# Squaring the decay on GpSimd in place of a second exponential, in the first two tiles of a hybrid layer

**Profile.** The page is one execution under the profiler, slowest core; times in us unless marked ns, Lnnn a source line. Parts: engine busy times, 40 slices in busy tenths (PEclk is TensorE's granted clock), DMA queues, the critical chain, the costliest instruction groups (busy, mean ns, idle before and its releaser), DMA issues.

```text
span 2073.6 us, 34614 instructions; the slowest of 8 cores (2064.5 to 2073.6 us)
## 1 busy us (share of the span) xinstructions
PE 2041.6 (98%) x10690; PEld 1012.4 (49%) x10690; DVE 1190.3 (57%) x1815; ACT 913.3 (44%) x1541; POOL 401.5 (19%) x816
## 2 busy tenths in 40 slices
PE   8999999999999999999999999999999999999998
PEld 3444444444444444444454455445565555455554
DVE  5889388525784267733665168624872687335243
ACT  5588476124651256412761157314742473133111
POOL 4323343112220122101210032002200321121000
PEclk9999999999999999999999999999999999999999
DMA  9965789997389865676655476447666746775662
GB/s 204 187 160 92 193 182 220 192 230 238 128 198 215 224 228 147 178 205 214 210 183 164 149 260 210 156 154 239 213 217 211 242 147 206 228 255 183 198 203 82
DMA packets 113671, 401.42 MB, mean 194 GB/s; under 512 B 14089, under 2 KB 14097, under 8 KB 113490
## 3 DMA queue, kind: packets, MB, share of 16 engines
q1 hardware_dynamic: 96786, 340.43, 49.7%
q0 software_dynamic: 16272, 57.68, 17.4%
q10 hardware_dynamic: 432, 1.09, 0.2%
HBM read 403.26 MB, written 53.54 MB: 220 GB/s over the span
## 4 chain that ended last, share of the span: by engine, by line
PE 93%; DMA 3%; ACT 1%; DVE 1%; issue 1%; POOL 0%; SPq 0%; DVEq 0%; ACTq 0%; POOLq 0%
PE ps L789 64%; PE ps L1385 14%; PE ps L1283 5%; PE ps L1079 5%; DMA xin<-xp 2%; PE ps L970 1%; PE ps L685 1%; PE ps L1398 1%; PE ps L1142 1%; DVE xcf L952 1%; DMA wring<-wall 1%; DMA x<-xp 1%; ACT ffT L679 0%; DVE xcf L948 0%; ACT ffT L1239 0%
## 5 line engine op out<-in xcount | busy, mean ns | idle before, releaser
L789 PE MATMUL ps<-xnT,wring 128*128 128x512 bf16 (+2 forms) x5696 | 1154.3, 359 | 4.1 <-ACT xnT L874 1.0
L789 PEld LDWEIGHTS ps<-xnT,wring 128*128 128x128 bf16 x5696 | 553.5, 98 | 551.0 <-issue 14.4
L1385 PE MATMUL ps<-wring,ffT 128*128 128x512 bf16 x1364 | 296.0, 379 | 0.0
L1364 ACT ACTIVATE sgt<-ps 128x512 f32<-128x512 f32 (+2 forms) x198 | 109.4, 555 | 409.1 <-PE ps L789 377.7
L1368 DVE SCALAR_TENSOR_TENSOR sgt<-sgt,ps 128x512 f32<-128x512 f32 (+2 forms) x198 | 125.3, 633 | 194.1 <-PE ps L789 191.8
L1385 PEld LDWEIGHTS ps<-wring,ffT 128*128 128x128 bf16 x1364 | 133.4, 98 | 160.8 <-issue 0.5
L952 DVE SCALAR_TENSOR_TENSOR xcf<-xa,vecs_sb,xcf 128x512 f32<-128x512 f32 (+2 forms) x240 | 164.9, 687 | 26.3 <-DVE xcf L952 0.9
L1370 DVE SCALAR_TENSOR_TENSOR ffT<-sgt,ps 128x512 bf16<-128x512 f32 (+2 forms) x198 | 125.9, 636 | 40.4 <-PE ps L789 36.5
L657 POOL TENSOR_SCALAR stats<-stats 128x1 f32<-128x1 f32 (+1 forms) x132 | 37.5, 284 | 460.1 <-ACT ffT L670 372.4
L501 POOL DMA_DIRECT2D wring<-wall x113 | 62.9, 557 | 319.7 <-PE ps L789 206.8
L1408 ACT ACTIVATE sgt<-ps 128x512 f32<-128x512 f32 x66 | 38.6, 594 | 194.5 <-PE ps L1385 182.8
(11 more groups left out here) (167 smaller groups left out, 2102.7 us busy)
## 6 DMA issues: line engine op xcount, KB each, us to landing
wring<-wsc SPq DMA_DIRECT2D x473, 512.0 KB, 4.5
wring<-wall POOLq DMA_DIRECT2D x107, 512.0 KB, 11.0
wsc<-wring SPq DMA_DIRECT2D x68, 512.0 KB, 8.7
x<-xp SPq DMA_DIRECT2D x31, 512.0 KB, 7.2
yp<-x SPq DMA_DIRECT2D x29, 512.0 KB, 6.9
xin<-xp SPq DMA_DIRECT2D x28, 512.0 KB, 6.5
wring<-wsc SPq DMA_DIRECT2D x12, 256.0 KB, 3.0
wring<-wall POOLq DMA_DIRECT2D x6, 256.0 KB, 6.8
```

The costliest lines, as they stand in the source:

```text
L789: mm(lambda e, k=k: e.matmul(ps[:, b, 0:nt], lhsT=wv[:, k, m * 128:(m + 1) * 128], rhs=rhsT[:, k, 0:nt], start=(k == 0), stop=(k == NCH - ...
L1364: act(lambda e: e.activation(out=sgt[:, i, 0:nt], in_=ps[:, b, 0:nt], func=AF.Tanh, scale=0.5), nt, [("ps", b)], [("sgt", i)])
L1385: mm(lambda e, j=j, kk=kk, b=b, PT=PT, col=col: e.matmul(ps[:, b, :], lhsT=ffT[:, j, col:col + 128], rhs=wv[:, kk, :], start=(j == 0), sto ...
```

**Timings so far.**

| | before |
|---|---|
| median of 3 runs | 2074.46 us |
| lowest, highest | 2071.74, 2078.29 us |
| profiled execution, its own time | 2075.16 us |
| its span (slowest core) | 2073.6 us |
| spans of the cores | 2064.5 to 2073.6 us |
| TensorE (PE) busy | 2041.6 us (98%) |
| VectorE (DVE) busy | 1190.3 us (57%) |
| ScalarE (ACT) busy | 913.3 us (44%) |
| GpSimd (POOL) busy | 401.5 us (19%) |
| chain that ended last | PE 93%, DMA 3%, ACT 1%, DVE 1%, issue 1%, POOL 0% |

**Task.**

```python
r = sigmoid(xh @ w_a + b_a)
i = sigmoid(xh @ w_x + b_x)
log_a = -LRU_C * r * softplus(-lam)
a = exp(log_a)
mult = sqrt(-expm1(2.0 * log_a))        # sqrt(1 - a^2)
u = mult * (i * x)
h = scan(h[t] = a[t] * h[t-1] + u[t])
```

**Modification.** In the unit of the first two tiles, gex writes a squared as the product of a with itself, on GpSimd, in place of the second exponential on ScalarE. It is 16 operations of 128x512 float32. The recorder notes the product as a pool operation, so that its estimated time, and with it the order of what follows, is worked out anew. The later tiles keep both exponentials.

```diff
@@ gex(c) @@
                     act(lambda e: e.activation(out=A, in_=E, func=AF.Exp, scale=hcn[:, c:c + 1], bias=hcn[:, c:c + 1]), nt,
                         [("chE", j), ("hcn",)], [("chA", j)], ptr=2, table="exp")
-                    act(lambda e: e.activation(out=E, in_=E, func=AF.Exp, scale=cneg[:, c:c + 1], bias=cneg[:, c:c + 1]), nt,
-                        [("chE", j), ("cneg",)], [("chE", j)], ptr=2, table="exp")
+                    if M == 2:
+                        pool(lambda e: e.tensor_tensor(out=E, in0=A, in1=A, op=ALU.mult), nt, [("chA", j), ("chE", j)], [("chE", j)])
+                    else:
+                        act(lambda e: e.activation(out=E, in_=E, func=AF.Exp, scale=cneg[:, c:c + 1], bias=cneg[:, c:c + 1]), nt,
+                            [("chE", j), ("cneg",)], [("chE", j)], ptr=2, table="exp")
```

**Forecast.** The prediction took TensorE to bound the kernel almost throughout; 2074.5 us less 1 us gained plus 2 us lost gave about 2075 us, with a range of 2068 to 2085 us.

**Effect.** Change in run time: +0.50%.

With the products on GpSimd the kernel is slower: 2085.74 us median against 2074.46 us, a ratio of 1.0050 with a 95% interval of 1.0036 to 1.0065; timed again on another chip, 1.0038 (1.0018 to 1.0059). The profiled execution has a span of 2088.3 us on its slowest core. Medians differ from chip to chip and hold a few runs in which the cores of one die were granted a lower clock, so ratios and means here are taken on one chip from the other runs alone.

The account below looks back on a forecast made before the run.

Parts of the forecast that it names:

- The ceiling of the gain: In 60 to 240 us: TensorE's 2.9 us idle plus at most 3.6 us of clock cap any gain at about 6.5 us.
- The work moved: First two tiles' 16 groups: 13.1 us of exponentials leave ScalarE, which has slack; about 20 us of products go to GpSimd.
- The longer chain from tanh to square root: In each group the chain grows by about 0.45 us; four buffers keep it off TensorE's path.
- The sum, 1 us gained and 2 us lost: Whole kernel: 2074.5 - 1 + 2, about 2075 us; the loss is for products waiting in GpSimd's queue and the new order.
- The new order: Order of what follows the products; priced together with products waiting in GpSimd's queue at 2 us lost.
- The strongest way to the slow side: GpSimd's in-order queue: a product behind a weight load waiting up to 10.9 us holds TensorE's evictions; one full wait gives 2086 us.

**Why the prediction was wrong in its size.**

The kernel lost 0.5%, about 10 us, where the forecast was no change (2075 us, within 0.3%, 63 in 100), with slower by over 0.3% at 25 in 100; the median of 2085.74 us lies just above the upper end of the range, 2085, and the ratio of 1.0050, which would give 2084.8 us, just inside. That the range came so near is luck: its upper part stood for a wait that did not happen.

**What causes the loss.** Two things of about the same size. The first is what the products do to VectorE. Sixteen products on GpSimd, with every other instruction in its old place, cost 3.9 us in the mean of the eight cores; fourteen extra ones whose results nobody waits for cost 4.0 us, so the cost is not in waiting for the result. They hold up VectorE: two multiplications in SBUF that take 0.68 us each took 2.77 us together while products ran, and VectorE's total of 1189.8 to 1190.3 us in three kernels without products is 1197.7 to 1201.2 us in six with them. A small part is GpSimd's own queue, where casts stand behind products: on the profiled core TensorE waited 1.2 us for such casts with the fourteen extra products, and for no cast in the kernel after. The second cause is that the change moved seven weight loads at the start and the order that follows them, which alone, with no product at all, cost 3.1 us. The difference between 3.9 and 3.1 us is within the error of about 1 us. The two together, without any other new timing, cost 10.1 us, as much as the whole change (10.0 us on the chip where it was timed beside them). How they meet is argued from the traces and not shown by a run: the moved loads put off work of VectorE, which with the moved loads alone did 28.90 us of it in the first 60 us and not 34.08; it then has less room, and a hold-up by a product reaches TensorE sooner. In the kernel after the chain runs 17.5 us through VectorE where it ran through matmuls, and TensorE is idle 4.4 us or more in 120 to 180 us on every core, where it was idle at most 0.86.

**The ceiling of the gain** (TensorE idles 2.9 us in 60 to 240 us, the clock is worth 3.6 us more): borne out so far as it goes. ScalarE lost 12.5 us of work and no time was won by it; sixteen products with the exponentials gone cost 3.9 us, fourteen beside the exponentials 4.0. No run took the exponentials away without products, so the gain itself wasn't measured.

**The work moved** (13.1 us off ScalarE, about 20 us onto GpSimd): right; the product took 1236 ns in the mean, forecast from the 1265 ns of another tensor_tensor on GpSimd.

**The longer chain from tanh to square root** (0.45 us a group, kept off TensorE's path by four buffers): priced at nothing, and nothing contradicts it, as the extra products that nobody waits for cost as much as the products in use.

**The sum, 1 us gained and 2 us lost:** this is the step that failed. The 2 us were put on products waiting in GpSimd's queue and on the new order. The loss measured about 10 us, and the term that was left out is VectorE's: the windows of the kernel before have it busy for 53.02 of 60 us in 120 to 180 us, and the prediction has no word on it. With the order unchanged, that term measured 3.9 us; the new order, of which the 2 us held a part, measured 3.1 us by itself. Slack was asked of the engine that gives the work and the one that takes it, not of the engine that is slowed beside it. VectorE's total rose from 1190.3 to 1200.6 us with the same instructions.

**The new order** was priced as what follows the products. It began before them: the first pass of the recorder chose another order of loads, which showed from 40 us on. With the loads held in their old order and the rest timed anew around the products, the loss was 4.4 us, near that of the products alone.

**The strongest way to the slow side** (a product behind a weight load that waits up to 10.9 us, giving 2086 us) came near in time and did not happen: in 60 to 220 us the loads in GpSimd's queue waited 12.5 us in all, where they had waited 49.9, and the products waited only for the exponential that they square.

**What stays open.** That products and moved loads cost 3 us more together than one by one rests on a difference with a standard error of 1.3 us. Part of the loss comes after the first two tiles: by the columns that TensorE has done, the kernel after is 6.7 us behind in the mean of its cores at 240 us and 9.7 at 500 us. In 400 to 500 us the slowest core's TensorE is idle 8.26 us, nearly all of it in one wait of 8.3 us behind a load of x, where the cores of the kernel before are idle 0.0 to 4.0 us; the variants with parts of the change show 0.0 to 9.6 us there. What makes that load late wasn't isolated. With the new order and the exponentials back on ScalarE the kernel lost 7.1 us, more than the moved loads alone; that run also loads ScalarE with 13 us for which its order was not timed, and what each part costs there is open.

**What to carry to other kernels.**

Before elementwise work goes to GpSimd, look at VectorE's busy share in the stretch: where it is near full, as at 53 of 60 us here, price every product at what it holds VectorE up, whether or not anyone waits for it. Where a program's order is worked out from estimated costs, compare the two orders before pricing a change, from the first instruction on, loads included. With eight cores, the mean of their spans can separate effects of a few us that the slowest core's time does not (3.1 us with an error of 0.5, where the ratio was 1.0003).

**What the runs showed of the hardware.**

Many of VectorE's operations in SBUF stretch beside a GpSimd product of 128x512 float32: a scalar_tensor_tensor from 0.68 to about 1.5 us, and, with the fourteen extra products, a tensor_scalar with one such input from 0.54 to 1.26 us. Others that overlap a product only in part keep their 0.68 us. A scalar_tensor_tensor that reads and writes PSUM stays at 0.75 us, even with a product beside it from end to end. GpSimd's product itself varied from 1029 to 1521 ns.

The Trainium skill, "SBUF — State Buffer", section "SBUF: two separate sides", says that VectorE and GpSimd share one pair of ports, held for a whole instruction by whichever comes first, and that VectorE's operations with two SBUF inputs (beside a GpSimd operation that reads SBUF) or in a two-port mode need it. The trace agrees: 0.68 us grew to about 1.5 us with two SBUF inputs, 0.75 us did not grow where one of the two inputs lies in PSUM.
